# A streaming encoder layer: experts in order of their counts, pooling inside attention, and a down projection in three passes throughout

## The chip, the cores and the metric

The kernel runs on one core of a Trainium2 chip. The metric is the device time of one execution in microseconds (us). Five engines run their own instruction streams and meet through semaphores: TensorE (PE; its weight loads are listed as PEld), VectorE (DVE), ScalarE (ACT), GpSimd (POOL) and SyncE (SP), which here only issues DMAs and waits. A q behind an engine's name (SPq) means its sequencer.

## The reference, cut to what matters

One layer over 1024 prompt and 64 sample tokens, D = 1024. A mixing sub-layer projects each token once; 512 columns go to a causal pooling mixer (four groups, one 128x128 map each), the rest to grouped attention over windows of 128. The channel sub-layer adds a shared SwiGLU expert and 64 routed ones, of which each token takes 6:

```python
def swiglu(h, wg, wu, wd):
    return (jax.nn.silu(h @ wg) * (h @ wu)) @ wd
...
    counts = jnp.bincount(flat_e, length=N_EXPERTS)
    padded = (counts + EXPERT_BLOCK - 1) // EXPERT_BLOCK * EXPERT_BLOCK
...
    def expert_block(args):
        xblk, e = args
        return swiglu(xblk, w_gate[e], w_up[e], w_down[e])
```

EXPERT_BLOCK is 128 and D_EXPERT 256, so an expert has 3 MB of weights in float32 and as many blocks as its tokens fill. With the inputs used here, 46 experts fill one block of 128 tokens, 17 fill two and one fills three: 83 tiles. In order of their index the experts with more than one tile are 0, 6, 13, 14, 21, 26, 27, 29, 37, 40, 43, 44, 45 (the one of three), 46, 47, 51, 56 and 59.

## The kernel before

The program runs in stages: adaLN modulation and the first projections (to 217 us), attention (217 to 279), output projection, norms and routing (279 to 425), the shared expert and the routing tables (425 to 545), the routed experts (545 to 1381) and a tail that adds and normalises (to the end).

**First projections.** The token tiles are normalised, transposed on PE (`transposes(t)`, L1677), modulated (`modulated`, L498) and split into a rounded part and a rest, in three thirds of the tokens. A product in float32 precision is made of three matmuls in the narrower fp32r format ("passes", L1718 to L1720): rounded by rounded, rounded by rest, rest by rounded. The weight columns are split likewise, the rounded part by ACT (`round_w`), the rest by DVE (`w_rest`, L1298). The later adaLN vectors are computed beside this (`late_piece`).

**Attention** goes over 17 chunks of queries. PE makes scores (L1776), DVE reduces them to maxima, ACT takes exponentials, PE transposes them and multiplies by the values (`pv`, L1803 and L1808); ACT or DVE copies the results (`copy_o`). The pooling mixer's maps (L1746) are made ahead of it, with their copies on ACT (L521).

**Routed experts.** A loop over tiles of 128 slots runs on every engine. In tile i PE does `expert_in(i)` (gate and up, 24 fp32r matmuls), `x_t(i + 1)` (eight transposes, L1957) and `expert_out(i - 1)`: the left 512 columns of the down projection as plain float32 matmuls on the raw weights (L1977, two matmuls, four records), the right 512 in three passes. ACT rounds the weights of the next expert (L1126 for gate and up, `round_down` L1190) and copies the transposed activations (`at_copy`: L1185 for the left half, L1186 for the right); DVE takes the rests (L558, `down_rest` L1612, L1580, L1625). A flag per tile says whether a new expert's weights are to be split there, so the second tile of an expert has no L558, L1612, L1126 or L1190. ACT scales each tile's result (`y_of`, L1203), and POOL gathers the tile's tokens and scatters its results by indirect DMA (queue q0).

**Weights** arrive in a ring of four raw slots, the rounded ones in a ring of two. SP does one turn per expert from the fifth on: load the last tile's number of the slot's previous owner into a register (L751), wait until that tile's gate and up are done, issue two gate and two up DMAs (L682), tell the engines that the previous down projection has landed (L760), wait for its own slot's down to be done, issue the down DMA (L686), and wait until its gate and up have landed (L765). So the loads of one turn are issued only when those of the turn before are in. Experts come in order of their index. The tables that say which tile is whose (`tables_a` to `tables_c`) are made on DVE during the shared expert's loop over nine token tiles, from the counts that `route_b` leaves.

## Time and profile before

| | us |
|---|---|
| median of 3 runs (1420.22 to 1424.56) | 1423.01 |
| the profiled execution, its own time | 1425.3 |
| its span | 1423.5 |
| PE busy (91% of the span) | 1292.0 |
| DVE busy (59%) | 834.3 |
| ACT busy (53%) | 757.4 |
| POOL busy (38%) | 538.6 |

The mean granted clock of PE is 0.967 of full speed. In the profile's account of the chain that ended last, PE has 52%, waits for DMA 25%, DVE 9%, SP's sequencer 5%. An engine's share of the span is an average over stages with different limits, so the views below are taken stage by stage.

### The profile page before, as it was taken

How to read it: one execution, taken by the hardware profiler on the slowest of the kernel's cores; microseconds unless marked ns; L12 is line 12 of the kernel's file. 1: busy time of each engine (PE TensorE's matmuls, PEld its weight loads, DVE VectorE, ACT ScalarE, POOL GpSimd, SP SyncE). 2: the span in 40 equal slices, each digit the busy share in tenths (PEclk: the TensorE clock that was granted, in tenths of full speed). 3: DMA queues.
4: the chain of work that ended last, by engine and by line, in shares of the span. 5: the costliest groups of instructions: out<-in, count | busy, mean ns of one | idle time of the engine just before them, and what ended most of it. 6: DMA issues, size and time to landing. Idle time of an engine off the chain costs nothing.

```text
span 1423.5 us, 26491 instructions
## 1 busy us (share of the span) xinstructions
PE 1292.0 (91%) x5993; PEld 933.3 (66%) x5994; DVE 834.3 (59%) x1378; ACT 757.4 (53%) x1096; POOL 538.6 (38%) x366
## 2 busy tenths in 40 slices
PE   4799998899998899899999999999999999999970
PEld 2577985445446677576676667776777777777740
DVE  3612608627887545666566665576666456676635
ACT  4412126534344446566666665676666456676633
POOL 1010000023666413444454454544454554555540
PEclk9799998999999999999999999999999999999985
DMA  9666124132223448999999999999999888999958
GB/s 361 222 191 222 47 87 155 49 144 89 84 73 105 169 143 269 305 305 319 320 292 312 321 314 320 300 296 317 316 332 313 234 215 266 275 328 296 307 125 252
DMA packets 117875, 334.25 MB, mean 235 GB/s; under 512 B 26125, under 2 KB 31345, under 8 KB 114508
## 3 DMA queue, kind: packets, MB, share of 16 engines
q1 hardware_dynamic: 77232, 274.63, 53.7%
q0 software_dynamic: 39088, 56.73, 18.7%
q10 hardware_dynamic: 1516, 2.39, 0.5%
q8 instruction: 21, 0.34, 0.1%
q14 instruction: 18, 0.15, 0.0%
HBM read 305.65 MB, written 62.35 MB: 259 GB/s over the span
## 4 chain that ended last, share of the span: by engine, by line
PE 52%; DMA 25%; DVE 9%; SPq 5%; issue 4%; ACT 3%; POOL 1%; DVEq 1%; ACTq 0%; POOLq 0%
DMA raw<-in_w_up_dram 21%; PE ps L1718 12%; PE ps L1719 11%; PE ps L1720 11%; PE ps L1977 5%; PE ps L1835 3%; PE ps L1957 3%; SPq L682 3%; DMA arena<-in_w_ada_dram 3%; SPq L751 1%; PE ps L1713 1%; POOL arena L862 1%; PE ps L1968 1%; ACT arena L1036 1%; DVE arena L1655 1%
## 5 line engine op out<-in xcount | busy, mean ns | idle before, releaser
L892 POOL DMA_INDIRECT y_acc<-arena,idxs x166 | 318.5, 1919 | 345.3 <-DMA y_acc<-arena,idxs 197.6
L558 DVE TENSOR_TENSOR lo_ring<-raw,hi_gate_up (+1 forms) x128 | 287.6, 2289 | 150.1 <-ACT hi_gate_up L1126 146.4
L1126 ACT ACTIVATE hi_gate_up<-raw (+1 forms) x128 | 238.1, 1909 | 108.7 <-SPq L765 80.4
L1718 PE MATMUL ps<-hi_gate_up,xTh 128*128 x664 | 266.3, 401 | 8.5 <-DVE xTl L1580 5.8
L1719 PE MATMUL ps<-lo_ring,xTh 128*128 x664 | 259.2, 390 | 0.0
L1720 PE MATMUL ps<-hi_gate_up,xTl 128*128 x664 | 259.1, 390 | 0.0
L1977 PE MATMUL ps<-raw,aT 128*128 x332 | 159.3, 603 | 8.8 <-ACT aTh L1186 8.6
L1718 PEld LDWEIGHTS ps<-hi_gate_up,xTh 128*128 128x128 f32 x664 | 124.7, 188 | 38.4 <-issue 14.9
L1720 PEld LDWEIGHTS ps<-hi_gate_up,xTl 128*128 128x128 f32 x664 | 124.7, 188 | 25.1
L883 POOL DMA_INDIRECT arena<-h_rows,idxg x86 | 97.2, 1131 | 115.8 <-DVE idxg L1589 88.9
L1719 PEld LDWEIGHTS ps<-lo_ring,xTh 128*128 128x128 f32 x664 | 124.8, 188 | 24.5
L1580 DVE TENSOR_TENSOR xTl<-ps,xTh 128x1024 fp32r<-128x1024 f32 x84 | 102.7, 1222 | 46.0 <-ACT xTh L1145 45.1
L1835 PE MATMUL ps<-wo,hT 128*128 128x512 f32 (+1 forms) x288 | 128.4, 601 | 0.5 <-ACT hT L1053 0.5
L862 POOL TENSOR_TENSOR arena<-arena 128x1024 f32<-128x1024 f32 (+1 forms) x9 | 22.0, 2442 | 262.0 <-DVE arena L1487 262.0
L1203 ACT ACTIVATE arena<-ps,wcol 128x1024 f32<-128x1024 f32 x83 | 91.5, 1102 | 53.6 <-PE ps L1720 30.0
L1145 ACT ACTIVATE xTh<-ps 128x1024 fp32r<-128x1024 f32 x84 | 86.4, 1029 | 32.1 <-PE ps L1957 32.0
L1612 DVE TENSOR_TENSOR lo_ring<-raw,hi_down (+1 forms) x64 | 78.5, 1227 | 41.0 <-ACT hi_down L1190 28.1
L1835 PEld LDWEIGHTS ps<-wo,hT 128*128 128x128 f32 (+1 forms) x288 | 52.4, 186 | 65.5 <-issue 64.5
L1718 PE MATMUL ps<-hi_down,aTh 128*128 x166 | 94.6, 570 | 0.0
L1977 PEld LDWEIGHTS ps<-raw,aT 128*128 128x128 f32 x332 | 57.0, 192 | 52.0 <-issue 51.8
L1221 ACT ACTIVATE arena<-ps 128x256 f32<-128x256 f32 x82 | 31.7, 387 | 110.9 <-PE ps L1720 110.9
L1957 PE MATMUL ps<-ident,arena 128*128 128x128 f32 x672 | 86.9, 272 | 1.7 <-DMA arena<-h_rows,idxg 1.7
(273 smaller groups left out, 2063.4 us busy)
## 6 DMA issues: line engine op xcount, KB each, us to landing
raw<-in_w_gate_dram SPq DMA_DIRECT2D x128, 512.0 KB, 5.7
raw<-in_w_up_dram SPq DMA_DIRECT2D x128, 512.0 KB, 8.6
raw<-in_w_down_dram SPq DMA_DIRECT2D x64, 1024.0 KB, 11.5
arena<-in_w_ada_dram SPq DMA_DIRECT2D x24, 1024.0 KB, 7.9
arena<-in_x_prompt_dram SPq DMA_DIRECT2D x16, 512.0 KB, 4.8
arena<-mod_rows SPq DMA_DIRECT2D x8, 512.0 KB, 20.1
out_dram<-arena SPq DMA_DIRECT2D x8, 512.0 KB, 3.2
h_rows<-arena SPq DMA_DIRECT2D x8, 512.0 KB, 2.6
```

The source lines that it names most:

```text
L558: return eng.tensor_tensor(lo_of(e, m), raw_of(e, m), hi_of(e, m).bitcast(F32), ALU.subtract)
L883: pool.indirect_dma_start(out=xg[b], out_offset=None, in_=h2_rows, in_offset=bass.IndirectOffsetOnAxis(ap=idxg[b][:, 0:1], axis=0), bounds ...
L892: pool.indirect_dma_start(out=y_acc[h], out_offset=bass.IndirectOffsetOnAxis(ap=idxs[b][:, 0:1], axis=0), in_=yw[b][:, HALF[h]], in_offset ...
L1126: act.activation(hi_of(e, m), raw_of(e, m), ACT.Copy).then_inc(round_gu, 1)
L1203: act.activation(yw[b], pair(2), ACT.Copy, scale=wcol[b][:, 0:1]).then_inc(yw_s, 1)
L1580: dve.tensor_tensor(xTl, pair(6).rearrange("p (k n) -> p k n", k=KD), xTh.bitcast(F32), ALU.subtract)\
L1718: pe.matmul(out, at_h, w_h, start=first, stop=False)
L1719: pe.matmul(out, at_h, w_l, start=False, stop=False)
L1720: return pe.matmul(out, at_l, w_h, start=False, stop=last)
L1835: ins = pe.matmul(bank(2 * (t % 2) + half)[0:ROWS[t], :], hT[:, k, P * t:P * t + ROWS[t]], wo[:, k, 512 * half:512 * half + 512], start=(k ...
L1957: ins = pe.transpose(pair(6)[:, P * k:P * (k + 1)], xg[b][:, P * k:P * (k + 1)], ident[:, :])
L1977: pe.matmul(bank(2), aT[:, k, :], down[:, k, 0:D - DN3], start=(k == 0), stop=(k == KF - 1))
```

## The change

Four things are changed.

1. `DN3` goes from 512 to 1024: the whole routed down projection is made in three passes. `expert_out` is twelve fp32r matmuls; before its first it waits for `lo_dn` and `ael_s`, where before the left half waited for the raw weights and `aeh_s` alone. The copy L1185 goes; L1190 and L1612 now go over 2048 elements per partition instead of 1024.
2. Experts are taken in an order that is worked out on the chip from their counts: the first four stay, the others are sorted by a key that spreads those of more than one tile evenly among those of one. `order_a` and `order_b` on DVE and three transposes and two matmuls on PE make it; `tables_a` runs on it one step later. SP loads the expert's number from `permi` in every turn. With the inputs used here the order begins 0 1 2 3 6 4 5 7 13 8 9 14 10 11 12 21.
3. The pooling maps move into attention: their 4352 columns are cut in 17 slices of 256, and chunk n's slice is multiplied after `pv(n)` into the unused half of its bank and copied on ACT ahead of the chunk's own copy. Attention starts when the projections' copies are done.
4. In the first projections PE's transposes of token tiles 6 and 7 stand after those of the adaLN row (L1697), ACT rounds weight columns 1 and 2 before it copies its second row tile, and DVE takes the rests of columns 1 to 3 and modulates the second third before its copy of the last tile. The first late adaLN round waits for the row tiles, and SP's load of biases and gains stands behind the first two late loads.

```diff
-DN3 = 512
+DN3 = D
...
+        POOLED = [[] for _ in CHUNKS]
         for g in range(NG):
-            for a, n_ in BLOCKS:
-                groups.append(("pool", g, a, n_))
+            edges = sorted({0, SEQ, N} | {b - N * g for b in range(0, NG * N, 256) if 0 < b - N * g < N})
+            for a, b in zip(edges, edges[1:]):
+                at_ = N * g + a
+                POOLED[at_ // 256].append((g, a, b - a, 256 + at_ % 256))
...
-            sp.wait_ge(silz_s, 2)
-            bias_and_gain(0)
             for i in range(ROUNDS * KD):
                 r_, k = i // KD, i % KD
+                if i == 2:
+                    sp.wait_ge(silz_s, 2)
+                    bias_and_gain(0)
...
-            def load_gate_up(g, s):
+            def load_gate_up(e, s):
 
                 for m, v in enumerate((gate_v, up_v)):
-                    src = v.rearrange("(g s) p n -> s g p n", s=RING)[s, bass.ds(g, 1)].rearrange("a p n -> (a p) n")
+                    src = v[bass.ds(e, 1)].rearrange("a p n -> (a p) n")
...
                     last_of = sp.value_load(lasti[0:1, :].rearrange("a (g s) -> a s g", s=RING)[:, s, bass.ds(g - 1, 1)],
                                             min_val=0, max_val=MAX_TILES - 1)
+                    e = sp.value_load(permi[0:1, :].rearrange("a (g s) -> a s g", s=RING)[:, s, bass.ds(g, 1)],
+                                      min_val=0, max_val=NE - 1)
                     sp.wait_ge(gu_mm, last_of + 1)
-                    load_gate_up(g, s)
+                    load_gate_up(e, s)
...
+            round_w(1)
+            round_w(2)
             row_tile_copy(ACT_TILES[1])
-            for j in range(1, NG):
-                round_w(j)
+            round_w(3)
...
             def copy_o(n):
                 act.wait_ge(pv_mm, n + 1)
                 qc = CHUNKS[n][0]
+                for g, a, n_, at_ in POOLED[n]:
+                    act.activation(hT[:, g, a:a + n_], bank(6 + n % 2)[:, at_:at_ + n_], ACT.Copy, scale=colv[:, 96 + g:97 + g])
...
             def at_copy(i):
                 act.wait_ge(at_mm, i + 1)
-                act.activation(aT, bank(5)[:, 0:DE].rearrange("p (k n) -> p k n", k=KF), ACT.Copy)
                 act.activation(aTh, bank(5)[:, 0:DE].rearrange("p (k n) -> p k n", k=KF), ACT.Copy).then_inc(aeh_s, 1)
...
+            def order_a():
...
+                link(dve.tensor_scalar(heavy, cnt, float(P), None, ALU.is_gt))
+                link(dve.tensor_scalar(light, cnt, float(P), None, ALU.is_le))
+                dve.memset(heavy[:, 0:RING], 0.0)
+                link(dve.memset(light[:, 0:RING], 0.0))
+                link(dve.tensor_tensor_scan(nheavy, ones[:, 0:NE], heavy, 0.0, ALU.mult, ALU.add))
+                link(dve.tensor_tensor_scan(nlight, ones[:, 0:NE], light, 0.0, ALU.mult, ALU.add))
...
+                link(dve.tensor_scalar(nheavy, nheavy, -1.0, w6[:, 0:1], ALU.add, ALU.mult))
+                link(dve.tensor_scalar(nlight, nlight, -0.5, w6[:, 1:2], ALU.add, ALU.mult))
...
+                dve.tensor_scalar(key[:, 0:RING], iotae[:, 0:RING], -10.0, None, ALU.add).then_inc(route_s, 1)
+
+            def order_b():
...
+                dve.tensor_scalar(place, iotae[0:NE, :], w6[0:NE, 3:4], None, ALU.is_equal).then_inc(route_s, 1)
...
+                link(dve.tensor_copy(permf, bank(7)[:, NE:2 * NE]))
+                dve.tensor_copy(permi[:, :], permf[0:1, :])
...
                 sh_acts(t)
                 sh_x(t + 1)
+                if t == 5:
+                    tables_a()
                 sh_act_rest(t)
...
                     route_b(NT - 2)
                     route_b(NT - 1)
+                    order_a()
                 if t == 4:
-                    tables_a()
-                if t == 5:
+                    order_b()
+                if t == 6:
                     tables_b()
-                if t == 6:
                     tables_c()
...
-                    for t in range(3 * g, min(3 * g + 3, NT - 1)):
+                    for t in range(3 * g, 3 * g + 3 if g < 2 else 3 * g):
                         transposes(t)
...
             ins.then_inc(mcol_mm, 1)
+            for t in range(6, NT - 1):
+                transposes(t)
...
+                for g, a, n_, at_ in POOLED[n]:
+                    pe.wait_ge(pooled, g + 1)
+                    pe.wait_ge(wpool_s, 16)
+                    o = HIST + a if a < SEQ else US + HIST
+                    ins = pe.matmul(bank(6 + b)[:, at_:at_ + n_], wpool[:, g, :], u[:, g, o:o + n_], start=True, stop=True)
                 ins.then_inc(pv_mm, 1)
 
-            pe.wait_ge(ev_s, len(groups))
+            pe.wait_ge(ev_s, N_PROJ)
...
             def expert_out(i, e):
                 pe.wait_ge(yw_s, i + 1)
-                pe.wait_ge(dn_ready, e + 1)
-                pe.wait_ge(aeh_s, i + 1)
-                down = raw_of(e, 2).rearrange("p (k n) -> p k n", k=KF)
-                for k in range(KF):
-                    pe.matmul(bank(2), aT[:, k, :], down[:, k, 0:D - DN3], start=(k == 0), stop=(k == KF - 1))
                 pe.wait_ge(lo_dn, e + 1)
                 pe.wait_ge(ael_s, i + 1)
-                for k in range(KF):
-                    ins = passes(bank(3), aTh[:, k, :], aTl[:, k, :], right(hi_of(e, 2))[:, k, :], right(lo_of(e, 2))[:, k, :],
-                                 k == 0, k == KF - 1)
-                ins.then_inc(dn_mm, 1)
+                swiglu_out(2, aTh, aTl, hi_of(e, 2), lo_of(e, 2)).then_inc(dn_mm, 1)
```

VectorE in the first projections, from the copy of token tile 6 to the rests of the second third, before (w1r is the rest of a weight column, hT the transposed tokens, hTl their rest):

```order
L1276 COPY hT<-ps 128x8x128
L1298 TENSOR_TENSOR w1r<-w_61,whu_73 128x8x128
L1276 COPY hT<-ps 128x8x64
L498 TENSOR_SCALAR hT<-hT,a,mods 128x384 x8
L1298 TENSOR_TENSOR w1r<-w_61,whu_74 128x8x128
L1298 TENSOR_TENSOR w1r<-w_61,whu_75 128x8x128
L1303 TENSOR_TENSOR hTl<-hT,hTh 128x384 x8
```

and now:

```order
L1314 TENSOR_TENSOR w1r<-w_61,whu_73 128x8x128
L1292 COPY hT<-ps 128x8x128
L1314 TENSOR_TENSOR w1r<-w_61,whu_74 128x8x128
L1314 TENSOR_TENSOR w1r<-w_61,whu_75 128x8x128
L512 TENSOR_SCALAR hT<-hT,a,mods 128x384 x8
L1292 COPY hT<-ps 128x8x64
L1319 TENSOR_TENSOR hTl<-hT,hTh 128x384 x8
```

The three weight rests stand ahead of the modulation of the second third, and the last tile's copy (64 columns) behind it.

SyncE, one turn of the routed loop, before (raw_52 to raw_54 are a slot's gate, up and down; ISA rows are waits and address registers):

```order
L751 TENSOR_LOAD lasti
L751 ISA x2
L753 REGISTER_ALU
L682 ISA
L682 DMA raw_52<-in_w_gate_dram 128x1024
L682 ISA
L682 DMA raw_52<-in_w_gate_dram 128x1024
L682 DMA raw_53<-in_w_up_dram 128x1024 x2
L757 REGISTER_ALU
L686 DMA raw_54<-in_w_down_dram 128x2x1024
```

and now:

```order
L763 TENSOR_LOAD lasti
L763 ISA x2
L765 ISA
L765 TENSOR_LOAD permi
L765 ISA x2
L767 REGISTER_ALU
L694 ISA
L694 DMA raw_52<-in_w_gate_dram 128x1024
L694 ISA
L694 DMA raw_52<-in_w_gate_dram 128x1024
L694 DMA raw_53<-in_w_up_dram 128x1024 x2
L771 REGISTER_ALU
```

One more register load, with its three ISA rows, stands between the old one and the first gate DMA.

VectorE in the shared expert's loop, from the last token tile's destinations (dest) to the next shared activations (L1469, L1461), before:

```order
L1455 SCALAR_TENSOR_TENSOR dest<-arena 64x6
L1469 TENSOR_TENSOR arena<-arena 128x256
L1461 TENSOR_TENSOR Xl_66<-hT,Xh_64 128x1024
L1474 TENSOR_TENSOR aTsl<-arena,aTsh 128x256
L1511 MEMSET prod 128x64
```

and now, the first rows of `order_a`:

```order
L1473 SCALAR_TENSOR_TENSOR dest<-arena 64x6
L1529 MEMSET prod 128x64
L1530 COPY prod<-ps 128x64
L1532 SCALAR_TENSOR_TENSOR prod<-prod 128x64 x8
L1533 TENSOR_SCALAR arena<-prod 128x64
L1534 TENSOR_SCALAR arena<-prod 128x64
```

Seventeen rows of `order_a` (the comparison that is made eight times counts as one) stand between the destinations and the activations that followed them at once before.

## Rows read from the trace of the kernel before

**Rows 1.** Busy time by window: busy us (instructions) per engine, clock, DMA share, GB/s

```profile
545.00:860.00 315.00, 298.66 (x1302) 217.45 (x1301) 203.35 (x251) 203.21 (x222) 148.28 (x88) 1.00 0.95 310
1000.00:1380.00 380.00, 374.44 (x1675) 282.13 (x1673) 231.79 (x308) 237.24 (x272) 192.22 (x116) 0.99 0.90 278
```

**Rows 2.** Chain of waits that ended last: start us, length us, what

```profile
937.52 10.73 DMA raw<-in_w_up_dram
...
950.59 12.21 DMA raw<-in_w_up_dram
...
1025.08 1.72 PE ps L1977 x4
...
1034.74 1.72 PE ps L1977 x4
```

**Rows 3.** TensorE's timeline, one tile of the routed loop, output half

```profile
1111.86 1.88 PE L1977 MATMUL ps<-raw,aT 128*128 x4
...
1113.81 0.40 PE L1719 MATMUL ps<-lo_ring,aTh 128*128 x1
...
1114.96 0.38 PE L1968 MATMUL ps<-ident,arena 128*128 128x128 f32 x2
```

**Rows 4.** What SyncE waited for, whole span

```profile
SPq L765 <- DMA raw<-in_w_up_dram: 404.8, 54, 10.1
```

**Rows 5.** SyncE's timeline, two turns while its ring was full

```profile
1111.32 0.85 SPq L682 DMA_DIRECT2D raw<-in_w_gate_dram  x2
...
1140.29 0.85 SPq L682 DMA_DIRECT2D raw<-in_w_gate_dram  x2
```

**Rows 6.** Line 751, the register load of every SyncE turn

```profile
L751 SPq FUSED_REGOPS  x105: 51/152/183, 551.4 to 1335.7; - x105
L751 SPq TENSOR_LOAD <-lasti x60: 253/260/882, 550.9 to 1335.5; - x60
```

**Rows 7.** Line 1203, one scaled copy of a tile's result each

```profile
L1203 ACT ACTIVATE arena<-ps,wcol x83: 1091/1097/1118, 548.7 to 1380.9; 128x1024 f32<-128x1024 f32 x83
```

**Rows 8.** DMA queues, 545 to 860 us

```profile
q1 hardware_dynamic: 21105, 78.26, 68.2%
q0 software_dynamic: 12602, 19.28, 27.1%
```

**Rows 9.** VectorE's timeline, two experts of one tile each

```profile
1243.74 4.50 DVE L558 TENSOR_TENSOR lo_ring<-raw,hi_gate_up  x2 [1.84 <-ACT hi_gate_up L1126]
...
1253.13 4.49 DVE L558 TENSOR_TENSOR lo_ring<-raw,hi_gate_up  x2 [1.57 <-ACT hi_gate_up L1126]
```

**Rows 10.** Costliest groups by line: busy, mean ns, idle before

```profile
L1612 DVE TENSOR_TENSOR lo_ring<-raw,hi_down (+1 forms) x64 | 78.5, 1227 | 41.0 <-ACT hi_down L1190 28.1 <-issue 11.9
...
L1190 ACT ACTIVATE hi_down<-raw (+1 forms) x64 | 68.2, 1065 | 5.4 <-issue 4.9
...
L1185 ACT ACTIVATE aT<-ps 128x256 f32<-128x256 f32 x83 | 31.0, 373 | 1.1 <-PE ps L1968 1.1
```

**Rows 11.** TensorE's timeline, first projections: idle before in brackets

```profile
39.99 2.98 PE L1677 MATMUL ps<-ident,arena 128*128 128x128 f32 x16
42.81 0.60 PE L1697 MATMUL ps<-ident,arena 128*128 128x128 f32 x4
...
64.28 0.69 PE L1718 MATMUL ps<-hTh,whu 128*128 128x384 f32 x1 [5.23 <-DVE w1r L1298]
```

**Rows 12.** Busy time by window, second weight column's matmuls

```profile
64.28:69.50 5.22, 5.22 (x16) 5.22 (x17) 5.22 (x11) 0.28 (x1) 0.00 (x0) 0.51 0.01 3
```

**Rows 13.** Chain of waits around the pooling matmuls

```profile
208.19 5.03 PE ps L1746 x14
...
214.18 0.69 PE ps L1776 x8
```

**Rows 14.** VectorE's timeline, shared expert and routing tables

```profile
483.45 0.42 DVE L1469 TENSOR_TENSOR arena<-arena 128x256 f32<-128x256 f32 x1 [2.23 <-ACT arena L1091]
...
487.70 2.05 DVE L1514 SCALAR_TENSOR_TENSOR prod<-prod 128x64 f32<-128x64 f32 x8
```

More of the change, by code:

```diff
@@ L289, in build @@
         tabr = hit[0].rearrange("p k e -> p (k e)")[:, 0:2 * P].rearrange("p (s c) -> p s c", c=2)
+        hit0, hit1 = [h_.rearrange("p k e -> p (k e)") for h_ in hit]
+        ntl_t, num_t = hit0[0:NE, 0:P], hit0[0:NE, P:2 * P]
+        key, heavy, light = [hit1[:, NE * k:NE * (k + 1)] for k in range(3)]
+        nheavy, nlight, permf = [hit1[:, NE * k:NE * (k + 1)] for k in range(3, 6)]
+        lower = light[0:NE, :]
+        same = heavy[0:NE, :]
+        place = nheavy[0:NE, :]
         ix8 = sb("ix8", [P, 8], U32)
@@ L1311, in _ @@
                 h_rest(0, k)
+            w_rest(1)
             xt_copy(6)
[L1313 removed]
+            w_rest(2)
+            w_rest(3)
+            dve.wait_ge(hta_s, 1)
+            dve.wait_ge(ht_s, 5)
+            for k in range(KD):
+                modulated(dve, 1, k).then_inc(hmd_s, 1)
             xt_copy(NT - 1)
+            for k in range(KD):
+                h_rest(1, k)
             dve.wait_ge(hta_s, len(ACT_TILES))
             dve.wait_ge(ht_s, NT - len(ACT_TILES))
[L1317 to L1322 removed]
             for k in range(KD):
@@ new lines, in order_a @@
+                for k, n_ in enumerate((nheavy, nlight)):
+                    link(dve.tensor_scalar(w6[:, k:k + 1], n_[:, NE - 1:NE], 1.0, None, ALU.max))
+                link(dve.reciprocal(w6[:, 0:2], w6[:, 0:2]))
+                link(dve.tensor_scalar(nheavy, nheavy, -1.0, w6[:, 0:1], ALU.add, ALU.mult))
+                link(dve.tensor_scalar(nlight, nlight, -0.5, w6[:, 1:2], ALU.add, ALU.mult))
+                link(dve.tensor_tensor(key, nheavy, heavy, ALU.mult))
+                link(dve.tensor_tensor(nlight, nlight, light, ALU.mult))
@@ L1935, in _ @@
                 if t == 5:
+                    pe.wait_ge(route_s, NT + 2)
+                    for k, row in enumerate((ntl_t, num_t)):
+                        ins = pe.matmul(bank(7)[:, NE * k:NE * (k + 1)], row, place, start=True, stop=True)
+                    ins.then_inc(route_mm, 1)
+                if t == 6:
                     pe.wait_ge(slots_s, NT + 1)
@@ L1946, in _ @@
                     sh_out(t - 1)
+                if t == 4:
+                    pe.wait_ge(route_s, NT + 1)
+                    for k, row in enumerate((key, ntl, iotae[:, :])):
+                        ins = pe.transpose(bank(6)[0:NE, P * k:P * (k + 1)], row, ident[:, :])
+                    ins.then_inc(route_mm, 1)
                 if t == 1:
```

60 lines of the change are left out of this document (30 added, 30 removed).

## Prediction

> **What bounds the kernel now.** I read the busy time by window first, then the chain of waits, then the timelines of the engines that the chain names. The page gives PE 91% of the span, which says where a gain could be and not how much. The routed loop is the long stage: its first scaled result stands at 548.7 us and its last at 1380.9 [rows 7], 832.2 us for 82 steps of one tile. The windows show two regimes in it [rows 1]: from 545 to 860 us the DMA engines are 0.95 busy, from 1000 to 1380 us they are 0.90 busy and PE is busy for 374.4 of 380 us. The chain says the same: up to 1000 us it alternates pieces of DMA of 10.73 and 12.21 us with short turns of SP, and behind that it is one tile of PE after another, 1034.74 - 1025.08 = 9.66 us each [rows 2]. At 9.66 us the 82 steps would take 792 us; 40 us of the loop are waits for weights. They come from unevenness: among experts of one tile the weights can't keep up, and among those of two (eight of them, one with three, stand from 37 to 51) the ring is full and SP stops loading: from 1111.32 to 1140.29 us lie 28.97 us between two turns [rows 5], where an ordinary turn takes (1111.32 - 551.9)/44 = 12.71 us (551.9 is the first turn's register load at 550.9 [rows 6] with the 1.0 us to its gate DMA). All 59 steps between SP's 60 turns take 1335.5 - 550.9 = 784.6 us [rows 6], 13.30 each, so (13.30 - 12.71) x 59 = 35 us were lost with a full ring. The floor of a turn is the traffic: from 545 to 860 us q1 had 68.2% and q0 27.1% of the engines' time [rows 8]; 315/12.71 makes 25 turns, so 8.6 us of weights each, and PE's 1302 records at 44 a tile [rows 1] make 29 tiles, so 2.94 us of gathers and scatters each, or 8.6 + 1.3 x 2.94 = 12.4 us per expert.
>
> **The change, part by part.**
>
> *Order of the experts.* With 18 experts of more than one tile spread among the light ones the ring no longer fills and empties: I count the 35 us as gone from SP's side. What comes next is the steady pace of the turns. At 12.71 us, 59 steps from 551.9 put the last turn's gate DMA at 1301.8; from there to the last result were 1380.9 - 1336.2 = 44.7 us before (1336.2: the last load [rows 6] and 0.7 us), so the last result would stand at 1346.5, 34 us sooner.
>
> *The second register load in SP's turn.* The old one costs 0.26 us and nearly two register operations of 0.15 each (105 for 60 loads) [rows 6], some 0.53 us. Nothing is queued behind it but the DMAs of its own turn, and SP waits for landed weights in 54 turns [rows 4], so all of it can lie on the path. Lower bound: the turn lies beside transfers. Between 937.52 + 10.73 = 948.25 and 950.59 [rows 2] SP took 2.34 us from one landing to its next up issue; 25 such turns are 58 us, but the DMA engines idled for only 5% of 315 us, 16 us [rows 1], since the down matrix of the turn before and the gathers are still moving. So a microsecond of turn costs 16/58 = 0.27 us of idling at most, and 0.53 us costs 0.15 a turn, 9 us in 59. Upper bound: all of 0.53 (31 us). I take 0.15, the value of the stretch in which the loop is bound in this way: last result at 1355. The trace has the loads at 0.253 to 0.882 us, 0.260 in the median [rows 6]. The Trainium skill (DMA: Bandwidth & Descriptors, Latency and other measured facts) gives a floor of about 600 ns for a `tensor_load`; by that the second load alone would be 35 us in 59 turns if none were hidden, and it speaks against the change, but the measured median is less than half of it.
>
> *Down projection in three passes.* On PE the four plain records and six passes run from 1111.86 to 1114.96, 3.10 us; five passes from 1113.81 to 1114.96 are 0.23 each [rows 3], so twelve are 2.76: 0.34 us less per tile, 28 us in 83, where PE is the bound. ACT loses L1185 (0.373) in each tile and pays at most 1.065 more per expert in L1190 [rows 10]; it idles beside both and is not the bound. DVE pays: L1612 takes 1.227 for 1024 and L558 2.25 for 2048 [rows 9, 10], so 1.05 us more per expert. That is not free: among experts of one tile DVE repeats every 1253.13 - 1243.74 = 9.39 us with 1.57 us of waiting in it [rows 9]. The row puts that wait down to ACT's rounding, but DVE reads two flags into registers there before the branch to L558, and two such loads at the 0.5 us of SP's [rows 6] are 1.1 of the 1.57. So the step becomes between 9.39 + 1.05 = 10.4 (no part of the wait is free) and 9.9 (0.5 us is); I take 10.2, over PE's 9.3. In an expert's second tile neither L558 nor L1612 runs, and PE's 9.66 - 0.34 = 9.32 holds. The new waits of `expert_out` (`lo_dn`, `ael_s`) stand behind 24 matmuls and eight transposes of the next tile, which cover L1186 and L1625; without that cover they would be under 1 us a tile. So the engines alone would take 45 x 10.2 + 37 x 9.32 = 804 us and end at 548.7 + 804 = 1353 (1362 by 10.4). Lower bound: DVE catches up in second tiles, 82 x 9.32, 1313; then DMA decides.
>
> *Sum of the loop.* DMA gives 1355, the engines 1353, and two equal limits over a pattern of one and two tiles add waits for each other: I put them at 9 us, as much as the register load, for want of a row that shows them. So 1364, 17 us sooner than 1380.9 (bounds: 1346 and 1386, the latter with the whole 0.53 and the same 9).
>
> *First projections.* PE made the transposes of tiles 6 and 7 from 39.99, and the row's at 42.81 behind them [rows 11]; with the order turned the row's wait only for their input, about 2 us sooner. The larger part: PE stood 5.23 us until 64.28 for a weight rest of DVE [rows 11], which was queued behind the last tile's copy and the modulation of the second third; in the new order these rests are ready first. The stall also dropped the clock: from 64.28 to 69.50 PE worked with 0.51 granted [rows 12], 1.2 GHz instead of 2.4, and 5.22 us of it would be 2.7 at the full clock. Sum -2 - 5.2 - 2.5 = -9.7. Next late is the modulation of the second third, behind two more weight columns of PE's work (some 8 us), so I keep -10 (bounds -5 and -12).
>
> *Pooling within attention.* The chain passes from 208.19 over 5.03 us of pooling matmuls to the first scores at 214.18 [rows 13]: 6 us go, and the wait for ACT's copy ahead of them, 1 us. The same matmuls then stand between `pv` and the next chunk's work on PE, 0.36 us each (5.03/14), and a copy on ACT in each chunk. If PE's idle time between chunks hides them they cost nothing; if not, the 5 us come back and the cut in 23 pieces adds some. I take 4 back: -3 (bounds -7 and +3).
>
> *Order and tables in the shared stage.* Seventeen instructions of `order_a` go ahead of shared activations that began at 483.45 after 2.23 us of idle [rows 14]. The eight comparisons alone are 2.05 us [rows 14], moved here from later; the rest at 0.15 to 0.3 each is 3.6: 5.7 us, less the 2.2 idle, so PE waits some 3 us for them. The tables finish later by less than 1 us, since their gather waits for scatters anyway. +3 (bounds 0 and +6).
>
> Sum against the profiled execution's 1425.3: -10 - 3 + 3 - 17 = -27, so 1398. The median of the runs shown, 1423.0, is 2.3 less, so I forecast 1396.
>
> **The rivals.**
>
> *The SP turn decides.* All of 0.53 us shows in each turn: the last result at 1346.5 + 31 = 1378, 3 us sooner than before, and the sum is -13: 1410. For it: 404.8 us of SP's waits are for weights [rows 4]. Against it: the DMA engines are 0.95 busy [rows 1]. From about 0.6 us a turn the loop's gain is gone.
>
> *Both limits hide.* DVE catches up in second tiles and the load lies beside traffic: last result at 1346.5, 34 us sooner, and with the other stages' 10 the sum is -44: 1379. For it: the heavy experts are spread so that at most three light ones come in a row. Against it: an expert of two tiles takes PE 18.6 us, one of one tile DVE 10.2, and the mean over 64 is as long as a turn, so neither side has slack to lend.
>
> *The order does nothing.* If the key spread nothing, DVE's price stays and the full ring too: about 1380.9 again, 1413. It needs the sort to fail, or the full ring to have another cause than runs of experts with two tiles. Against it: the order as given by the counts has 6, 13, 14 and 21 one by one between light ones.
>
> *Slower: DVE sets every tile.* If the longer L1612 delays L1580 of every next tile, second ones too, the step is 10.4 us everywhere: 82 x 10.4 = 853, the last result at 1401, 21 us later, and the sum +11: 1434. From a mean step of 10.27 us on (832.2 + 10 over 82) the kernel is slower than before. Against it: second tiles have none of the two instructions that make the step long.
>
> **How the numbers follow.** Forecast 1396, own range 1387 to 1405: 0.55. SP's turn, 1405 to 1420: 0.17. Both hidden, 1375 to 1387: 0.14. The order does nothing, 1408 to 1418: 0.07. Slower, 1428 to 1440: 0.07. The range of 8 in 10 takes most of the second and third: 1382 to 1414. A measurement of this kernel tells 0.3%, 4.3 us, from no change; below 1418.7 lie the forecast, both-hidden, and most of SP's turn and the idle order: 0.88 faster, 0.06 same, 0.06 slower.
>
> **What would show it.** In the profile after: no gap between gate DMAs over 20 us, and turns of 12.8 to 13 us; the last scaled result near 1354 (1364 less the earlier stages' 10); L1612's line at 2.3 us, and VectorE repeating every 10.2 us among experts of one tile, PE every 9.3 in second tiles; the plain float32 down matmuls gone; the second weight column's matmuls at about 55 us at full clock; the first scores some 17 us sooner; shared activations of the fifth tile some 3 us behind. I am wrong if turns take over 13.2 us, if PE's step stays at 9.66 or grows in second tiles, or if the ring still fills.

## The result and the profile after

The changed kernel takes 1415.45 us (median of 20 runs, 1408.32 to 1428.45) against 1423.94 us before (20 runs, 1418.21 to 1429.08): a ratio of 0.9946, interval 0.9925 to 0.9967, some 8 us. Forecast were 1396 us and a range of 1382 to 1414. The direction was right; two thirds of the gain did not come.

The profiled execution took 1410.0 us with a span of 1408.2, 5 us under the median, so its stages are read beside those of the experiments. The first and last scaled results, the answer to [rows 7], and the two register loads of SP's turn, the answer to [rows 6] (line: duration min/median/max in ns, first and last start in us):

```profile
L1219 ACT ACTIVATE arena<-ps,wcol x83: 1091/1098/1120, 536.7 to 1365.7; 128x1024 f32<-128x1024 f32 x83
```

```profile
L763 SPq TENSOR_LOAD <-lasti x60: 254/262/772, 538.7 to 1313.9; - x60
```

```profile
L765 SPq TENSOR_LOAD <-permi x60: 252/258/1022, 539.6 to 1314.6; - x60
```

The stages ahead of the loop are 12 us shorter (536.7 against 548.7), the loop 3 us (829.0 against 832.2), the tail the same. The 12 us are this execution's luck in part: in ten of eleven experiments with both the new projections and pooling within attention, the first result stands between 541.2 and 544.3, in one at 537.7; where neither was changed it stands at 547.0 to 550.5. About 7 us of the 8 are thus gained ahead of the loop, and the loop, from which I expected 17, gave about nothing.

SP's 59 steps now take (1313.9 - 538.7)/59 = 13.14 us each, and none is over 17: the full ring of [rows 5] is gone. But the ordinary turn grew from 12.71 to 13.14. The chain of waits of the kernel after, the answer to [rows 2] (start, length, what):

```profile
907.94 10.03 DMA raw<-in_w_up_dram
918.14 0.26 SPq L763
918.80 0.26 SPq L765
...
921.15 10.40 DMA raw<-in_w_up_dram
```

From one landing, 907.94 + 10.03 = 917.97, to the next up issue at 921.15 it is 3.18 us, where it was 2.34 in the pair of [rows 2]. Over all such gaps in the two chains of waits, 40 after and 28 before, the mean went from 2.53 to 3.27 us: the second load costs 0.74 us of turn, not 0.53. Between the loads and the first gate DMA the chain shows register operations and time in which SP shows nothing. Over 41 ordinary turns the DMA engines' busy share, taken in half microseconds around the gate issue, dips to 0.70 where it dipped to 0.82, and the dip is about 0.3 us deeper in sum.

What the full ring had really cost stands in the windows of the kernel before (columns as in [rows 1]), the ordinary turns up to 1112 us, the full ring behind them, and all of SP's turns:

```profile
552.00:1112.00 560.00, 538.54 (x2380) 397.80 (x2379) 360.48 (x456) 359.68 (x400) 267.96 (x163) 1.00 0.96 311
1112.00:1195.00 83.00, 82.40 (x369) 61.65 (x368) 40.99 (x65) 45.84 (x54) 42.23 (x27) 1.00 0.81 217
552.00:1336.00 784.00, 760.60 (x3378) 565.74 (x3377) 498.29 (x639) 502.53 (x561) 384.85 (x231) 1.00 0.94 300
```

and the whole of SP's turns after:

```profile
540.00:1315.00 775.00, 739.30 (x3509) 595.64 (x3510) 559.41 (x639) 532.10 (x483) 423.34 (x230) 1.00 0.94 303
```

While SP stood still the DMA engines were still 0.81 busy, with what had been issued and with the gathers and scatters of the experts of two tiles. Only (0.96 - 0.81) x 83 = 12 us of transfer time was lost there, not 35. The work for the DMA engines is about the same before and after (0.94 x 784 = 737 us and 0.94 x 775 = 729): the idling of one stretch is gone, and every turn idles more. The second load is a part of that (e1, e10).

In the down projection itself TensorE's and VectorE's instructions have the lengths worked out. TensorE's timeline after (answer to [rows 3]): first of twelve passes and the next tile's transposes,

```profile
1103.03 0.48 PE L1778 MATMUL ps<-hi_down,aTh 128*128 x1
...
1105.85 0.38 PE L2037 MATMUL ps<-ident,arena 128*128 128x128 f32 x2
```

2.82 us instead of 3.10, and VectorE's longer rest (answer to [rows 10]):

```profile
L1668 DVE TENSOR_TENSOR lo_ring<-raw,hi_down (+1 forms) x64 | 146.7, 2292 | 48.2 <-ACT hi_down L1206 47.3
```

Ahead of the loop, the projections run on without the stall of [rows 11] and the low clock of [rows 12]; from 46 to 66 us the window after reads 19.59 us of PE busy in 20 at a clock of 1.00:

```profile
46.00:66.00 20.00, 19.59 (x117) 17.71 (x117) 20.00 (x46) 14.20 (x29) 0.00 (x0) 1.00 0.77 283
```

Scores (L1831) begin at 191.8 us, 22 us sooner than in [rows 13], and the output projection (L1895; L1835 before) at 263.9 instead of 279.4:

```profile
L1831 PE MATMUL ps<-arena x136: 272/323/686, 191.8 to 251.2; 64*128 64x192 f32 x120, 64*128 64x64 f32 x8, 64*128 64x128 f32 x8
```

```profile
L1895 PE MATMUL ps<-wo,hT x288: 592/592/1061, 263.9 to 413.1; 128*128 128x512 f32 x128, 128*64 128x512 f32 x16
```

So attention grew by 7 us, and by 9 in most experiments. The windows show why: with the pooling matmuls in it, attention holds 62.7 us of busy PE where it held 54.8, and PE has few gaps left to take them. In the second quarter, before and after, it went from 12.03 busy of 14 to 14.14 of 15.

```profile
228.00:242.00 14.00, 12.03 (x89) 7.26 (x89) 12.27 (x29) 10.14 (x44) 0.00 (x0) 0.93 0.18 70
```

```profile
205.00:220.00 15.00, 14.14 (x102) 8.60 (x102) 12.49 (x32) 11.86 (x49) 0.00 (x0) 1.00 0.79 292
```

### The profile page after: what moved, and what is told of

Same layout as the page of the kernel before. It is cut to its first block, busy times and chain, and to the rows that moved or that the text cites. A ratio compares the mean times of both kernels' runs of the same rounds, so it can differ in the third digit from the quotient of the medians.

```text
span 1408.2 us, 27111 instructions
## 1 busy us (share of the span) xinstructions
PE 1269.2 (90%) x6188; PEld 966.8 (69%) x6189; DVE 905.3 (64%) x1406; ACT 793.1 (56%) x1024; POOL 580.6 (41%) x366
## 4 chain that ended last, share of the span: by engine, by line
PE 39%; DMA 33%; DVE 9%; SPq 8%; issue 5%; ACT 4%; POOL 1%; DVEq 1%; ACTq 0%; POOLq 0%
DMA raw<-in_w_up_dram 29%; PE ps L1778 10%; PE ps L1779 9%; PE ps L1780 9%; SPq L694 4%; PE ps L1895 3%; DMA arena<-in_w_ada_dram 3%; PE ps L2026 2%; SPq L763 2%; SPq L765 2%; PE ps L1773 1%; POOL arena L876 1%; ACT arena L1051 1%; DVE arena L1711 1%; PE ps L1831 1%
## 5 line engine op out<-in xcount | busy, mean ns | idle before, releaser
L906 POOL DMA_INDIRECT y_acc<-arena,idxs x166 | 352.7, 2125 | 316.0 <-DMA y_acc<-arena,idxs 176.7
L1668 DVE TENSOR_TENSOR lo_ring<-raw,hi_down (+1 forms) x64 | 146.7, 2292 | 48.2 <-ACT hi_down L1206 47.3
L1778 PE MATMUL ps<-hi_down,aTh 128*128 x332 | 139.2, 419 | 21.7 <-DVE aTl L1681 21.3
L897 POOL DMA_INDIRECT arena<-h_rows,idxg x86 | 105.7, 1230 | 99.3 <-DVE idxg L1645 72.0
L1779 PE MATMUL ps<-lo_ring,aTh 128*128 x332 | 131.7, 397 | 0.0
L1780 PE MATMUL ps<-hi_down,aTl 128*128 x332 | 131.5, 396 | 0.0
L1895 PE MATMUL ps<-wo,hT 128*128 128x512 f32 (+1 forms) x288 | 128.4, 601 | 1.0 <-ACT hT L1070 1.0
L1206 ACT ACTIVATE hi_down<-raw (+1 forms) x64 | 122.6, 1916 | 10.0 <-issue 6.1
L1895 PEld LDWEIGHTS ps<-wo,hT 128*128 128x128 f32 (+1 forms) x288 | 52.4, 186 | 65.6 <-issue 64.5
L1778 PEld LDWEIGHTS ps<-hi_down,aTh 128*128 128x128 f32 x332 | 63.6, 192 | 39.9 <-issue 28.9
```

The lines of the kernel that those rows point to most:

```text
L897: pool.indirect_dma_start(out=xg[b], out_offset=None, in_=h2_rows, in_offset=bass.IndirectOffsetOnAxis(ap=idxg[b][:, 0:1], axis=0), bounds ...
L906: pool.indirect_dma_start(out=y_acc[h], out_offset=bass.IndirectOffsetOnAxis(ap=idxs[b][:, 0:1], axis=0), in_=yw[b][:, HALF[h]], in_offset ...
L1206: act.activation(right(hi_of(e, 2)), right(raw_of(e, 2)), ACT.Copy).then_inc(round_dn, 1)
L1668: dve.tensor_tensor(right(lo_of(e, 2)), right(raw_of(e, 2)), right(hi_of(e, 2)).bitcast(F32), ALU.subtract)\
L1778: pe.matmul(out, at_h, w_h, start=first, stop=False)
L1779: pe.matmul(out, at_h, w_l, start=False, stop=False)
```

## The experiments

**Theory 1**: in the loop the DMA engines set the pace and idle in each of SP's turns, so that a register load there costs time and an earlier issue gains it. **Theory 2**: VectorE's longer rest sets the pace. Ratios are against the kernel before; 0.001 is 1.4 us; the changed kernel has 0.9946.

**e1_prefetch**, both loads ahead of the wait for the turn before:

```diff
                     load_down(e, s)
+                    if s < RING - 1:
+                        following = numbers(s + 1)
 
                     sp.wait_ge(gu_slot[s], g * 64 + 64)
```

> The changed kernel with SP's two register loads of a turn moved ahead of the wait for the landing of the turn before, in three turns of four; the same DMAs in the same order. Theory 1 (SP's turn is exposed: from landing to the next up issue it takes about 3.2 us instead of 2.3, and the DMA engines idle for about a third of that): the turn's gap falls to about 1.6 us in 45 of 60 turns, 0.5 us less idling each, 24 us in all, so about 1392 us and turns of about 12.7 us. Theory 2 (VectorE's longer rest of the down weights sets the pace): at most 3 us of change, 1412 to 1415.

Measured 1402.54 us, ratio 0.9857 (0.9827 to 0.9886): 13 us less than the changed kernel. The turns take 12.76 us, and the chain shows the gap at 1.86 us (903.63 + 9.98 = 913.61 to 915.47):

```profile
903.63 9.98 DMA raw<-in_w_up_dram
...
915.47 11.48 DMA raw<-in_w_up_dram
```

Theory 1 holds, at about half of the gain that I put on it: the time from the last gate issue to the last result rose from 50 to 59 us, so the engines seem to lag behind the weights now.

**e4_load**, the kernel before with a second load from a table that holds the index itself, and the weights addressed by that number, as in the changed kernel:

```diff
+                    e = sp.value_load(permi[0:1, :].rearrange("a (g s) -> a s g", s=RING)[:, s, bass.ds(g, 1)],
+                                      min_val=0, max_val=NE - 1)
                     sp.wait_ge(gu_mm, last_of + 1)
```

> The kernel before with the second register load in every SP turn (from a table that holds the index itself, so the order is the same) and no other change. Theory 1 (each load opens 0.8 us of gap and 0.3 us of idling DMA engines where weights set the pace): 44 turns of 12.7 us become 13.0, 8 to 13 us, less what the full ring around 1100 us gives back: 1428 to 1436 us. If the load lies beside transfers, as I predicted for the most part (0.15 us a turn): 1424 to 1428.

Measured 1432.14 us, ratio 1.0062 (1.0033 to 1.0090): 9 us for one load in each turn, within what theory 1 expected.

**e10_three_loads**, the changed kernel with the load of `permi` made twice:

```diff
                     e = sp.value_load(permi[0:1, :].rearrange("a (g s) -> a s g", s=RING)[:, s, bass.ds(g, 1)],
                                       min_val=0, max_val=NE - 1)
+                    e = sp.value_load(permi[0:1, :].rearrange("a (g s) -> a s g", s=RING)[:, s, bass.ds(g, 1)],
+                                      min_val=0, max_val=NE - 1)
```

> The changed kernel with a third register load in every SP turn, to double the suspected cost. Theory 1: turns go from 13.13 to about 13.4 us and the time up by 12 to 20 us, to 1428 to 1435. If the second load's cost is hidden: within 4 us of 1415.

Measured 1429.18 us, ratio 1.0048 (1.0028 to 1.0069): 14 us for one more. Turns went from 13.13 to 13.33 us. The mean gap from a landing to the next up issue went from 3.27 to 3.84 us. Undone, added alone and doubled, the load behaves as theory 1 says.

**e5_deep**, the next gate and up issued before the wait for the last ones; **e6_before_deep** is the same edit in the kernel before:

```diff
                     load_gate_up(e, s)
 
+                    sp.wait_ge(gu_slot[s - 1], g * 64 + (64 if s else 0))
+                    sp.sem_inc(gu_ready, 1)
...
                     load_down(e, s)
-
-                    sp.wait_ge(gu_slot[s], g * 64 + 64)
-                    sp.sem_inc(gu_ready, 1)
```

> The changed kernel with SP issuing the next expert's gate and up before it waits for those of the expert before, so that two turns are under way at once. Theory 1: the DMA engines' idling in each turn goes (0.66 us of 13.13 in 59 turns, 39 us at most), until the engines' own pace stops it: turns of 12.4 to 12.7 us and 1380 to 1395 us. Theory 2: the transfers only wait in the full ring, and the time stays at 1408 or above.

> The kernel before with SP issuing the next expert's gate and up ahead of its wait for the ones before. Theory 1 (SP's turn is exposed wherever weights set the pace, the order of the experts apart): up to 1000 us the turns fall from 12.7 to 12.2 us, but the ring fills sooner, and with PE's 9.66 us a tile the loop can't be under 792 us: 1400 to 1412 us. If the turn was hidden behind transfers in the kernel before: 1424 within 4 us.

Measured 1397.01 us, ratio 0.9826 (0.9798 to 0.9855), and 1415.55 us, ratio 0.9945 (0.9925 to 0.9965). The deeper turn brings 17 us with the new order and 8 with the old, where the ring still fills (four turns in a row of 19.3, 29.0, 19.6 and 20.8 us). I was too hopeful for both: e5 lies 2 us above my 1380 to 1395, e6 4 us above my 1400 to 1412.

**e2_index**, the sort's key set to the index, so that all of its work and both loads stay:

```diff
-                dve.tensor_scalar(key[:, 0:RING], iotae[:, 0:RING], -10.0, None, ALU.add).then_inc(route_s, 1)
+                dve.tensor_scalar(key[:, :], iotae[:, :], -10.0, None, ALU.add).then_inc(route_s, 1)
```

> The changed kernel with the sort's key set to the expert's index, so that experts come in order of their index while every instruction of the sort and both register loads stay. If the order of the experts brought what I counted (35 us of full ring), this takes that back less what three passes save where PE is the bound: turns of 20 to 29 us return around 1100 us, and the time is 1425 to 1440. If the order brought nothing, it stays at 1415 within 4 us.

Measured 1427.02 us, ratio 1.0021 (1.0000 to 1.0043). The order is worth 11 us in the changed kernel. Turns of 26.5, 20.3 and 20.0 us return, as expected, but the ordinary ones ahead of them take 12.9 us instead of 13.1: 16 us gained by the order in SP's turns, of which 6 go again between the last gate issue and the last result (44.5 against 50.4 us).

**e3_half**, the left half in plain float32 again, the rest of the change kept:

```diff
-DN3 = D
+DN3 = 512
...
+                pe.wait_ge(dn_ready, e + 1)
+                pe.wait_ge(aeh_s, i + 1)
+                down = raw_of(e, 2).rearrange("p (k n) -> p k n", k=KF)
+                for k in range(KF):
+                    pe.matmul(bank(2), aT[:, k, :], down[:, k, 0:D - DN3], start=(k == 0), stop=(k == KF - 1))
```

> The changed kernel with the left half of the down projection in plain float32 again (the order of the experts, the pooling and the projections stay). Theory 2 (VectorE's 1.05 us more per expert sets the pace): VectorE's step among experts of one tile goes back to 9.4 us and the time falls by 10 to 20 us, to 1395 to 1405. Theory 1 (weights and SP's turn set the pace): the turns stay at 13.1 us and the time within 4 us of 1415.

Measured 1405.65 us, ratio 0.9876 (0.9846 to 0.9905): 10 us less than the changed kernel. Its profile shows the same 13.11 us per turn, but the profiled execution was the slowest of the six, 1414.37 us, and can't show where the 10 us lie. Theory 2 holds too, as a second cost.

**e9_three_passes**, the kernel before with `DN3 = D` and the new `expert_out` alone:

```diff
-DN3 = 512
+DN3 = D
...
-                    pe.matmul(bank(2), aT[:, k, :], down[:, k, 0:D - DN3], start=(k == 0), stop=(k == KF - 1))
...
+                swiglu_out(2, aTh, aTl, hi_of(e, 2), lo_of(e, 2)).then_inc(dn_mm, 1)
```

> The kernel before with the whole down projection in three passes and nothing else changed. Theory 2 (VectorE's longer rest costs in every run of experts of one tile): VectorE repeats every 10.2 us there instead of 9.4, 1430 to 1436 us. Theory 1 (weights set the pace up to 1000 us, and behind that PE's 0.34 us less a tile about meets VectorE's 0.8 us more per expert): 1424 within 4 us. If PE's saving comes through wherever PE is the bound: 1410 to 1415.

Measured 1428.87 us, ratio 1.0043 (1.0022 to 1.0064): the passes alone make the kernel 6 us slower. It lies between my two expectations.

**e11_prefetch_half** joins the edits of e1 and e3, **e7_deep_half** those of e5 and e3:

> The changed kernel with SP's register loads ahead of the wait as in e1 and the left half of the down projection in plain float32. Three passes cost about 10 us with the loads in the turn (e3) and 7 with the deeper turn (e7). If the two costs are of different engines and add, this is 7 to 10 us under e1: 1392 to 1396. If the loads had only hidden that VectorE is the bound, more: 1388 or under. If three passes cost nothing here: 1402.

> The changed kernel with the deeper turn of e5 and the left half of the down projection in plain float32. In e5 the loop took 810 us, 9.8 a tile, and the time from the last gate DMA to the last result rose to 60 us, so the engines set its pace. If VectorE's rest of 2048 down columns is that pace (theory 2 as the second limit behind theory 1), this goes to PE's 9.66 us a tile, 792 to 800 us for the loop, and 1380 to 1390 us. If not, it stays at 1397 within 4 us or gets slower by PE's 0.34 us a tile.

Measured 1396.49 us, ratio 0.9810 (0.9785 to 0.9835), and 1390.30 us, ratio 0.9769 (0.9739 to 0.9798). By the ratios they are 7 us and 8 us faster than e1 and e5, which have the three passes: the two costs add. e7 is the fastest kernel of this study, 2.3% under the kernel before; it is the change without its first part and with a deeper turn. Windows of 740 us, e5 above and e7 below (PE is first):

```profile
545.00:1285.00 740.00, 720.62 (x3439) 581.86 (x3440) 547.23 (x623) 523.49 (x473) 408.86 (x226) 1.00 0.97 312
```

```profile
545.00:1285.00 740.00, 734.24 (x3313) 555.76 (x3311) 491.96 (x630) 495.40 (x551) 372.10 (x227) 1.00 0.97 314
```

PE is busy for 99% in e7 and 97% in e5, the DMA engines 0.97 in both: with the deeper turn both are near their limit at once.

**e14_rest_more**, e7 with one more VectorE subtraction of 1024 elements per expert; its result goes to an unused bank:

```diff
                     down_rest(e + 1)
+                    dve.tensor_tensor(pair(0), right(hi_of(e + 1, 2)).bitcast(F32), right(hi_of(e + 1, 2)).bitcast(F32), ALU.subtract)
```

> e7 (deeper turn, left half in plain float32) with one more VectorE subtraction of 1024 elements per expert behind each rest of the down weights, into an unused PSUM bank; its result is not used. If VectorE's longer rest is what three passes cost, this shows it without them, 6 to 9 us: 1395 to 1400 us (TensorE keeps its 9.66 us, so it can be a little worse than e5's 1397). If VectorE has room: 1390 within 3 us.

Measured 1398.11 us, ratio 0.9843 (0.9821 to 0.9865): 8 us lost by the medians and 10 by the ratios, without any of the passes. A microsecond more of VectorE's work per expert is enough to cost what three passes cost. ACT's longer rounding (L1206, 1.92 us instead of 1.07) was not tried alone.

**e13_deep_768**, e7 with 768 columns in passes and 256 plain:

```diff
-DN3 = 512
+DN3 = 768
...
+                for out, n in ((bank(2)[:, D - DN3:512], slice(0, DN3 - 512)), (bank(3), slice(DN3 - 512, DN3))):
```

> e7 with 768 of the 1024 down columns in three passes and 256 in plain float32. VectorE pays half of the 1.05 us per expert and TensorE's down half falls by about 0.1 us a tile. If VectorE's rest is the price of three passes and falls away once it fits under TensorE's step: 1386 to 1390 us. If the price grows in proportion: 1394. If it lies in the shape of TensorE's work (more, shorter matmuls): 1394 or more.

Measured 1397.03 us, ratio 0.9826 (0.9811 to 0.9842): half of the passes cost as much as all of them in e5. A dose below which the cost is free was not found; here TensorE also has six more matmuls a tile, and which of the two weighs more was not tried.

**e8_pool_ahead**, the changed kernel with the pooling maps ahead of attention:

```diff
+        for g in range(NG):
+            for a, n_ in BLOCKS:
+                groups.append(("pool", g, a, n_))
...
-                for g, a, n_, at_ in POOLED[n]:
-                    pe.wait_ge(pooled, g + 1)
```

> The changed kernel with the pooling maps ahead of attention again. By the prediction the move is worth 3 us, so this is 3 us slower, 1418 us: the first scores 7 us later, attention 4 us shorter. By the profiles of the kernels with the move, attention lengthened by 9 us (65.2 to 74 us from the first scores to the output projection), more than was gained in front of it: then this is 2 us faster, about 1413.

Measured 1416.49 us, ratio 0.9951 (0.9926 to 0.9977). Its scores begin at 201.9 us, the output projection at 266.4, which lies among the 263.9 to 271.3 of the others. The move is worth nothing that can be told from zero.

**e12_front**, the kernel before with the projections and the pooling alone (parts 3 and 4 of the change, as in its diff), and **e15_front_deep**, the same with e6's edit:

> The kernel before with the reordered projections and pooling within attention, and without the order of the experts and the three passes. In the profiles of the kernels with the change the output projection begins 12.6 us sooner (279.2 to 266.6 in the mean), and the shared stage then gives 4.8 us back to the sort. If that reading is right, the front alone brings 12 to 13 us, 1411 us, more than the whole change. If the earlier start is given back elsewhere (as the weights arrive at their own time): 1416 to 1424.

> e12 (only the projections and the pooling changed, experts in order of their index) with the deeper turn: e7 without the sort. The ring still fills at experts 37 to 51, so DMA time is lost there that the deeper turn can't give back: about 1403 us (e12 less e6's 8), so that the order is worth 13 us in e7. If the order's worth is only that of a shallow turn: 1390.

Measured 1411.91 us, ratio 0.9922 (0.9895 to 0.9948), and 1408.94 us, ratio 0.9909 (0.9890 to 0.9927). The front alone brings 11 us, at least as much as the whole change. From the start of the output projection to the first result e12 and e15 take 271.4 and 274.2 us, the eleven kernels with the sort 272.8 to 276.1 (274.1 in the mean), and the kernels with the old front 269.3 to 269.9. So the sort costs about 1 us, less than the 2.8 between the two kernels without it, and some 3 us of the earlier start are given back in that stretch without it; where, was not tried. e15 lies at neither of my two values (1403 and 1390): the deeper turn gives e12 only 2 or 3 us, where it gave the kernel before 8, and why was not tried. e15 differs from e7 in the sort, its order and the second load: with the deeper turn these are worth 20 us together, more than the 13 that I expected and more than the order with the shallow one (e2).

## Why the prediction was wrong, point by point

**The bound** was read rightly: weights up to 1000 us, TensorE behind that, and a full ring within TensorE's stretch. The order does empty the ring.

**The order of the experts: the term that was mis-sized most.** I counted the length of the long turns as lost, 35 us, and the order was worth 11 (e2). That alone is more than the 19 us between forecast and result. The step that failed is "I count the 35 us as gone from SP's side": where the DMA engines are the limit, what is lost is their idle time, 12 us in that window, not the time in which the engine that issues stands still. With the deeper turn the idle time gives only the size: e15's full ring has 89 us at 0.81 where its ordinary turns have 0.97, 14 us, against the 20 between e15 and e7. The ordinary turns of 12.71 us were quick partly because the scatters of many second tiles ran during the long ones; spread evenly they run in every turn. This second half is read from the turns of e2 and was not tried by itself.

**The second register load** was put at 0.15 us of 0.53 a turn, 9 us in all. Alone it costs 9 us (e4), which meets the sum; in the changed kernel one more costs 14 (e10), and the changed kernel's two, out of the way in three turns of four, give 13 back (e1). Its length was wrong (0.74 us of turn in the mean, not 0.53), and the share that shows up as idling (about 0.3 of 0.74, two fifths) lies above the 0.27 that I took. The Trainium skill's floor of about 600 ns (DMA: Bandwidth & Descriptors, Latency and other measured facts) is more than twice what the load itself shows, 258 and 262 ns in the median, and less than what the turn lost, 740 ns in the mean.

**Three passes** were counted as even, with the engines' pace as a second limit 2 us below the DMA's. They cost 6 to 10 us wherever they were put in or taken out (e9, e3, e11, e7). That VectorE's longer rest can cost this much was right (e14). In the sum it stands only in the 9 us that I added, for want of a row, for waits between two limits of nearly one size, and that size was about what the passes cost, by luck more than by working: VectorE's step is shorter than my 10.2 us. Its timeline in the changed kernel, from one expert's gate and up rests over the long down rest to the next, 9.72 us with 0.94 us of wait still in it:

```profile
1207.32 4.49 DVE L569 TENSOR_TENSOR lo_ring<-raw,hi_gate_up  x2 [1.73 <-ACT hi_gate_up L1143]
...
1212.16 2.29 DVE L1668 TENSOR_TENSOR lo_ring<-raw,hi_down  x1
...
1217.04 4.49 DVE L569 TENSOR_TENSOR lo_ring<-raw,hi_gate_up  x2 [0.94 <-ACT hi_gate_up L1143]
```

A part of the way by which VectorE's work reaches the path stands in TensorE's waits (last numbers: idle time before the group, and what ended it). I had counted the new waits of `expert_out` as covered by 24 matmuls and eight transposes. Ahead of the down projection's first matmuls, before and after:

```profile
L1977 PE MATMUL ps<-raw,aT 128*128 x332 | 159.3, 603 | 8.8 <-ACT aTh L1186 8.6
L1778 PE MATMUL ps<-hi_down,aTh 128*128 x332 | 139.2, 419 | 21.7 <-DVE aTl L1681 21.3 <-issue 0.2
```

So TensorE waits 21.3 us for VectorE's rest of the activations, where it waited 8.6 for ACT's copy. VectorE takes that rest behind those of the next gate and up weights, so late weights have a part in it; with the deeper turn the two waits are 8.6 us (e5) and 1.0 (e7). Ahead of gate and up, e7 and e14:

```profile
L1778 PE MATMUL ps<-hi_gate_up,xTh 128*128 x664 | 266.0, 401 | 3.8 <-DVE xTl L1636 1.7 <-issue 1.4
L1779 PE MATMUL ps<-hi_gate_up,xTh 128*128 x664 | 266.5, 401 | 11.1 <-DVE xTl L1636 8.3 <-issue 1.8
```

With nothing but the added subtraction that wait for VectorE is 6.6 us longer, near the 7.8 us by which e14's loop is longer in the two profiles (811.6 against 803.8). Whether these waits are all of it is open.

**First projections and pooling**: together -13 by the prediction, and the output projection starts 8 to 16 us sooner than before (e12: 10). Within that, the scores come 17 to 23 us sooner against 17 and pooling within attention gave nothing (e8) against 3: with its gaps filled PE bounds that loop, and 9 us came back instead of 4.

**Order and tables in the shared stage**: +3 by the prediction. The stretch is longer by 5 us in the mean, of which about 1 is the sort's (e12, e15 against the others); the seventeen instructions of `order_a` take 5.7 us as worked out, and most of them are hidden.

**The rivals.** Two of them have the result in their range, and neither for its reason. "The order does nothing", 1413 us with a chance of 0.07, is the nearest, but the full ring is gone and the order is worth 11 us. "The SP turn decides", 1410 us with a chance of 0.17, takes the order at its full 34 us and the load at 31; the runs show 11, and 9 to 14, so that it comes near because two errors cancel. "DVE sets every tile" did not come true as put (1434 us), but e9 shows its sign: alone, the passes make the kernel slower. Of my three signs of being wrong none showed: turns of 13.14 us stay under 13.2, the ring does not fill, and TensorE's step from tile to tile falls to 9.3 us in about a third of the steps, though its median rises from 9.66 to 9.8. These signs were set too wide for an error of this size.

The sum of the measured parts, front -11, sort +1, order -11, load +9, passes +6, is -6 us; the kernel shows -8, within what these ratios leave open (3 to 4 us each). In another way: e12 is 11 us faster than the kernel before, e2, which adds the sort's work, the load and the passes to it, 14 us slower than e12 (16 by the parts), and the order then gives 11 back. With the load at 14 and the passes at 10, as measured in the changed kernel, the sum would be +3, so these two may cost more there than in the kernel before. Beside the order every term of the prediction was near: front -13 (measured -11), sort and tables +3 (+1), load +9 (9 to 14), waits between limits +9 (passes 6 to 10).

## What to carry to other kernels

Of the time that an issuing queue stands still, count what the transfer engines idle meanwhile: take the busy share of the window (12 us here, 11 measured), not the length of the stall (35). Where two limits are within a few per cent, neither hides what is added to the other, and neither shows it in full: here 9 to 14 us of some 44 us added to SP's turns (0.74 in 59), and 6 to 10 of the 68 added to VectorE (146.7 - 78.5). Measure such a part instead of putting it at nothing, and look first for what sits between one landing and the next issue: issuing one step ahead brought more here (8 and 17 us) than the order, the passes and the pooling together. A part that is neutral by its sum (three passes) should be measured alone before it rides along with a gain.

## What the runs showed of the hardware

More of VectorE's work with two operands makes GpSimd's issue of its scatters (indirect DMAs, L906 and L905) take longer. Its mean duration goes with what VectorE does in the down rest (behind the bar: busy us, mean ns), the changed kernel, e7, e13 and e14:

```profile
L906 POOL DMA_INDIRECT y_acc<-arena,idxs x166 | 352.7, 2125 | 316.0 <-DMA y_acc<-arena,idxs 176.7 <-ACT arena L1219 100.1 <-issue 29.7
```

```profile
L905 POOL DMA_INDIRECT y_acc<-arena,idxs x166 | 316.8, 1909 | 344.0 <-DMA y_acc<-arena,idxs 222.8 <-ACT arena L1219 90.2 <-issue 26.9
```

```profile
L905 POOL DMA_INDIRECT y_acc<-arena,idxs x166 | 335.3, 2020 | 310.7 <-DMA y_acc<-arena,idxs 196.6 <-ACT arena L1219 79.5 <-issue 27.1
```

```profile
L905 POOL DMA_INDIRECT y_acc<-arena,idxs x166 | 362.0, 2181 | 273.0 <-DMA y_acc<-arena,idxs 131.9 <-ACT arena L1219 101.1 <-issue 30.4
```

1909 ns with 1024 elements of rest per partition and expert (e7), 2020 with 1536 (e13), 2125 with 2048 (the changed kernel), 2181 with twice 1024 (e14). All runs agree: 1887 to 1943 in the eight kernels with 1024, 2091 to 2164 in the seven with 2048. e14 against e7 changes VectorE's work alone. The Trainium skill (VectorE: DVE Perf Modes, Two Vector instructions with no wait between them) says that an instruction with two SBUF operands reads one of them through an interface that it shares with GpSimd; that fits, and no run here shows the interface itself. Whether the slower scatters are how VectorE's microsecond reaches the path was not tried.

The clock at the start of attention differs between executions of the same code: 0.74 granted from 191.8 to 205.0 us in the changed kernel's profile, 0.50, the lower of the two levels (1.2 GHz), from 191.4 to 205.0 in e1's. PE was busy 2 us longer there (10.06 against 8.07), which is about the difference between attention's 72 and 74 us.

```profile
191.80:205.00 13.20, 8.07 (x54) 5.36 (x54) 8.88 (x27) 7.89 (x38) 0.00 (x0) 0.74 1.03 293
```

```profile
191.40:205.00 13.60, 10.06 (x50) 6.66 (x52) 8.34 (x26) 8.43 (x39) 0.00 (x0) 0.50 1.03 285
```
